# A new order of projection, transform and fold steps in the fourth block of every batch

### What is the reference?

```python
h = rms_norm(x, pre_g[l])
p = jnp.einsum('bsd,de->bse', h, w_in[l])
u_a, v_a, g_a, z_b, g_b = jnp.split(p, [D_A, 2 * D_A, 3 * D_A, 3 * D_A + D_B], axis=-1)
a = spatial_gating(gelu(u_a), gelu(v_a), w_s[l], b_s[l], ln_g[l], ln_b[l]) * jax.nn.silu(g_a)
    # v = layer_norm(v); mixed = w_s applied over the 128 positions of a chunk + b_s; u * mixed
b = fourier_mix(z_b, w_f[l], b_f[l]) * jax.nn.silu(g_b)
    # Re(FFT over sequence and over 128 channels of a group), then a 128x128 matrix per group
y = jnp.einsum('bse,ed->bsd', jnp.concatenate([a, b], axis=-1), w_out[l])
x = x + rms_norm(y, post_g[l])
```

### What was edited?

In the fourth block of a batch, `fold` goes from behind the first u group to the front of the block. The z groups and `zN` stand behind the third u group, where they stood behind the second gb group, and the fourth u group stands between `zN` and the first transform tile. Between the first tile and `B` there are seven projection groups, where there were five, and two of them stand between the second tile and the third. The broadcast of the row factors (`rb`) and the four `h` steps of the next block stay directly in front of the z groups, and so come behind the third u group. The last batch has no `rb` and `h` in its fourth block. The `x` steps keep their places. No arithmetic is changed.

```diff
@@ -107,10 +107,13 @@
                 tasks += gate
             else:
                 t = [tile(b, i) for i in range(5)]
-                tasks = v + u + gb[0:2] + z(n) + [("zN", b)]
-                tasks += t[0] + gb[2:3] + t[1] + gb[3:4] + t[2] + ga[0:1] + t[3] + ga[1:2] + t[4] + ga[2:3] + [("B", 16 * b + g) for g in range(4)] + ga[3:4] + gate
+
+                yield ("fold", n)
+                del at[4]
+                tasks = v + u[0:3] + z(n) + [("zN", b)] + u[3:4]
+                tasks += t[0] + gb[0:1] + t[1] + gb[1:3] + t[2] + gb[3:4] + t[3] + ga[0:1] + t[4] + ga[1:3] + [("B", 16 * b + g) for g in range(4)] + ga[3:4] + gate
                 if m < N:
-                    at[9] = [("rb", m)] + four("h", m)
+                    at[6] = [("rb", m)] + four("h", m)
                     at[15] = loads
                 at[18] = [("xr", 16 * b + p) for p in range(5)]
             yield from run(tasks, at)
```

### Where does the old version spend its time?

How to read it: one execution, slowest core, us unless ns; L and a number is a source line. 1 busy time by engine, 2 the same in 40 slices (tenths; PEclk the granted TensorE clock), 3 DMA queues, 4 the chain that set the end, 5 groups by cost and what they waited for, 6 DMA issues and landing times.

```text
span 900.5 us, 13333 instructions; the slowest of 8 cores (897.7 to 900.5 us)
## 1 busy us (share of the span) xinstructions
PE 828.2 (92%) x4368; PEld 426.0 (47%) x4368; DVE 570.9 (63%) x857; ACT 378.7 (42%) x762; POOL 263.0 (29%) x521
## 2 busy tenths in 40 slices
PE   4694998798999999998999999998999999998993
PEld 4443454354444554554444554554444554554441
DVE  0445367368887555568886564568887554549884
ACT  2241636452335555442335555452335555442331
POOL 0030222222344323222344323322344323312342
PEclk9997999999999999999999999999999999999998
DMA  8778286655486434445387424445486434004484
GB/s 235 232 242 230 74 237 188 189 145 182 138 283 235 141 95 140 147 128 182 116 297 255 140 71 164 140 132 194 142 284 233 140 95 140 1 1 141 154 281 174
DMA packets 44562, 151.61 MB, mean 168 GB/s; under 512 B 5488, under 2 KB 5648, under 8 KB 44368
## 3 DMA queue, kind: packets, MB, share of 16 engines
q1 hardware_dynamic: 35344, 117.47, 43.4%
q0 software_dynamic: 9152, 33.30, 9.3%
HBM read 117.16 MB, written 33.55 MB: 167 GB/s over the span
## 4 chain that ended last, share of the span: by engine, by line
PE 78%; DVE 8%; DMA 4%; issue 4%; POOL 2%; ACT 2%; SPq 1%; DVEq 0%; ACTq 0%; POOLq 0%
PE p_M L449 30%; PE p_M L581 25%; PE p_M L447 10%; PE p_M L500 6%; DMA s_T<-w_out 2%; PE p_M L564 2%; DVE s_H L745 2%; PE p_M L517 1%; PE p_M L460 1%; DMA s_xt<-xT 1%; DVE s_T L833 1%; PE p_M L475 1%; DVE s_T L828 1%; ACT s_xs L598 1%; DVE s_T L827 1%
## 5 line engine op out<-in xcount | busy, mean ns | idle before, releaser
L449 PE MATMUL p_M<-s_H,s_wi 128*128 128x512 bf16 x1536 | 350.2, 383 | 5.8 <-DVE s_H L745 4.8
L449 PEld LDWEIGHTS p_M<-s_H,s_wi 128*128 128x128 bf16 x1536 | 149.8, 98 | 190.6 <-issue 9.3
L890 POOL TENSOR_TENSOR s_gu<-s_gu,s_sga 128x512 bf16<-128x512 bf16 x64 | 73.7, 1152 | 260.9 <-ACT s_sga L656 260.9
L689 ACT ACTIVATE s_gv<-p_M 128x512 f32<-128x512 f32 x128 | 75.1, 592 | 156.3 <-PE p_M L581 156.3
L447 PE MATMUL p_M<-s_wi,s_H 128*128 128x512 bf16 x512 | 115.6, 384 | 6.7 <-ACT s_sga L656 5.6
L581 PE MATMUL p_M<-s_wo,s_sgb 128*128 128x512 bf16 x512 | 121.0, 379 | 0.0
L581 PE MATMUL p_M<-s_wo,s_gu 128*128 128x512 bf16 x512 | 120.9, 379 | 0.0
L745 DVE TENSOR_TENSOR s_H<-s_xt,p_M 128x1024 bf16<-128x1024 f32 x64 | 73.9, 1219 | 61.4 <-PE p_M L475 61.4
L850 DVE TENSOR_TENSOR s_zt<-p_M,s_postg 128x512 f32<-128x512 f32 x128 | 82.5, 686 | 38.9 <-ACT s_gv L689 37.2
L788 DVE SCALAR_TENSOR_TENSOR p_M<-p_M,s_cols,s_cst 128x512 f32<-128x512 f32 x64 | 48.1, 751 | 71.9 <-PE p_M L517 71.8
L447 PEld LDWEIGHTS p_M<-s_wi,s_H 128*128 128x128 bf16 x512 | 50.2, 99 | 66.4 <-issue 10.2
(11 more groups left out here) (94 smaller groups left out, 879.5 us busy)
## 6 DMA issues: line engine op xcount, KB each, us to landing
s_xt<-xT SPq DMA_DIRECT2D x64, 512.0 KB, 7.2
s_xs<-x SPq DMA_DIRECT2D x60, 512.0 KB, 7.5
s_he<-x SPq DMA_DIRECT2D x24, 512.0 KB, 5.6
s_ho<-x SPq DMA_DIRECT2D x24, 512.0 KB, 6.1
out<-s_he POOLq DMA_DIRECT2D x24, 512.0 KB, 4.1
out<-s_ho POOLq DMA_DIRECT2D x23, 512.0 KB, 5.3
s_vn<-x SPq DMA_DIRECT2D x16, 512.0 KB, 5.9
out<-s_vn POOLq DMA_DIRECT2D x16, 512.0 KB, 5.2
```

The costliest lines, as they stand in the source:

```text
L449: m = h.matmul(pm[:].rearrange("p (a c) -> p a c", a=2), lhsT=wi[:, k, c0 + 128 * j:c0 + 128 * (j + 1)], rhs=halves(Hn[:, k, :]), start=k ...
L689: h.activation(out=gv[j % 2][:], in_=pM[bank[kind, o, dh]][:], func=AF.Square, scale=1.0 / 32.0, accum_out=col(SSY, 2, o, dh))._wait_ge(mm ...
L890: h.tensor_tensor(out=gus, in0=gus, in1=sga[o % 2][:], op=ALU.mult)._wait_ge(sga_done, o + 1).then_inc(gm_done, 1)
```

### How fast was the old version?

| what | before |
|---|---|
| time, median of 3 runs (lowest to highest) | 903.88 us (902.44 to 905.75) |
| span of the profiled execution, slowest core | 900.5 us |
| spans of the 8 cores | 897.7 to 900.5 us |
| PE busy (TensorE matmul) | 828.2 us, 92% |
| DVE busy (VectorE) | 570.9 us, 63% |
| ACT busy (ScalarE) | 378.7 us, 42% |
| POOL busy (GpSimd) | 263.0 us, 29% |
| mean granted TensorE clock of the slowest core | 0.982 |

### What was predicted before the run?

TensorE was taken to bound the fourth block. From 903.9 us, 27 was added (22 of row-factor waits, 5 of slow clock) and 19 taken off (about 4.8 a batch), giving 912; it predicted 911.5 us, range 906 to 917.

### Faster or slower?

The kernel now needs 0.86% more time.

| what | before | after |
|---|---|---|
| time, median of the runs of this comparison | 904.15 us | 912.0 us |
| ratio, with its 95% interval | | 1.0086 (1.0066 to 1.0107) |
| span of the profiled execution, slowest core | 900.5 us | 911.2 us |
| PE busy, slowest core | 828.2 us | 834.1 us |
| mean granted TensorE clock, slowest core | 0.982 | 0.972 |

The change makes the kernel slower by 0.86%, some 7.8 us. Three runs after took 910.80, 911.27 and 912.73 us, and a fourth took 1010.81 us with the cores of one die slow; the ratio leaves that one out, and the median of the other three is 911.27 us where the table's 912.0 has all four. The spans of the eight cores are 904.6 to 911.2 us in the profiled execution, partly because the start-up of a core varies: its first fourth block began anywhere from 164.7 to 169.1 us.

What follows compares the result with a forecast made beforehand.

Steps and rivals of the forecast that it cites:

- The fold in front delays the factors: Fourth block: v statistics stand behind the fold on VectorE, so GpSimd's row factors come about 2.5 us later, at 395.5.
- a wait of 7.3 us: TensorE at the row-factor broadcast, reached at 388.3 with factors at 395.5; in three batches, 22 us in all.
- The slow clock behind the new wait: After the broadcast wait: if the clock falls as behind the B wait, 1.6 us each, 5 us more.
- The gain from the B wait: Fourth block, ahead of B: the wait of about 2.95 us a batch shrinks to some 0.7, so 2.2 goes.
- that from its clock: Matmul group behind the B wait: about 1.6 us of slow clock a batch goes with the wait.
- the wait of 0.95 ahead of the first tile: Fourth block: a u group covers the copy of zN, so 0.95 us a batch goes.
- The other side: Whole kernel: an end that is not slower; chances 0.04 faster and 0.10 within 0.3%.
- The strongest case: Clock stays up behind the broadcast wait, B wait goes entirely: 22 us come, 22 go, time 904 us.

### Why was the prediction right, and which of its sizes were off?

The prediction was 911.5 us, slower, and the measured time is 912.0. The direction and the mechanism held. Three of its terms were off in size and largely cancel, so that the total came within 0.5 us is luck.

**The main cause: TensorE waits for the next block's row factors.** The change brings TensorE to the broadcast of these factors three projection groups earlier, and it takes its instructions in order. The factors were ready only just in time before: GpSimd ended them at 393.01 us in the second batch, and TensorE started the broadcast 0.5 us later, without a wait:

```profile
393.51 0.61 PE L475 MATMUL p_M<-s_ident,s_rhl 128*128 128x128 bf16 x8
```

After the change TensorE stood 6.1 us there in the second batch and 6.2 in the third, and 6.3 to 8.0 in the first. With the broadcast and the `h` steps behind it moved behind the z groups and `zN`, and everything else left as changed, the kernel took 888.5 us where the changed one took 912.0. With the broadcast and these steps moved three groups earlier alone, in the kernel before, it took 925.7 where that one took 902.9. Both show the cause from its two sides.

**The fold in front delays the factors, but by half of what was said.** The prediction had them 2.5 us later, as the fold pushes the statistics of v back on VectorE and GpSimd takes the row factors behind the last of these, and from this a wait of 7.3 us (its own terms give 7.2). The statistics did start 2.5 us later. But from the block's first v matmul to the broadcast it is 18.4 us with the fold in front and 17.0 with the fold put back behind the first u group, so the delay of the factors is 1.3 us, and the wait was 6.1 to 6.2 in the second and third batch. The prediction left out that the fold used to run beside the last two GpSimd steps of the factors and made them slow. Before the change they took 0.47 and 1.07 us. The first of them, and the second operation of the fold:

```profile
391.39 0.47 POOL L879 CAST s_rhl<-s_stt 128x4 bf16<-128x4 f32 x1
...
391.73 1.22 DVE L764 TENSOR_TENSOR s_ho<-s_H 128x2048 bf16<-128x2048 bf16 x1
```

With the fold alone moved to the front of the kernel before, they take 0.19 and 0.20 us:

```profile
393.18 0.19 POOL L881 CAST s_rhl<-s_stt 128x4 bf16<-128x4 f32 x1
393.45 0.20 POOL L882 TENSOR_TENSOR s_rhl<-s_stt,s_rhl 128x4 bf16<-128x4 f32 x1
```

That gives back 1.15 us of the 2.5. The fold reads two operands in SBUF on VectorE while GpSimd reads there too. The Trainium skill, "SBUF — State Buffer", section "Who interferes with whom", says that such a VectorE instruction contends with a GpSimd instruction that reads SBUF; the trace agrees, with 1.07 us against 0.20. In it each of the two slow steps ends within 0.06 us of the VectorE operation beside it (391.86 and 391.81, 393.01 and 392.95).

The row factors start at 397.77, directly behind the last reciprocal root, because they stand behind it in GpSimd's instructions. The Trainium skill, "PSUM — Partial Sum Buffer", section "Engine vs sequencer instructions", says that the queues of ScalarE, VectorE and GpSimd are strict first in, first out; the trace agrees. That order is not the only tie, which the prediction did not see. The squares of x that the factors need were complete only 0.23 us earlier, at 397.54. ScalarE makes them behind its v groups, and there it had itself waited for VectorE's layer norm of v (`s_vn`):

```profile
391.60 0.60 ACT L651 ACTIVATE s_gv<-p_M 128x512 f32<-128x512 f32 x1 [4.97 <-DVE s_vn L781]
...
397.33 0.21 ACT L601 ACTIVATION_READ_ACCUMULATOR s_xs<-s_xs 128x1 f32 x1
```

So taking the row factors ahead of the root on GpSimd alone could bring them forward by at most some 0.2 us (an estimate from these rows; no run here tried it).

**The slow clock behind the new wait was sized too small.** The prediction took 1.6 us a wait, from the projection group behind the B wait (the wait of TensorE for the last piece of T, ahead of the first `B` group): 3.47 us, where a group within a row of six takes 1.75 (which gives 1.7). From the broadcast to the fourth u group TensorE took 9.48 us in the second batch (399.92 to 409.40), and the same work takes 6.7 at full clock, so it was 2.8 there. Over the 24 such blocks of the eight cores it was 1.3 to 2.9, 2.2 in the mean. Together the three waits and their clock cost 18.7 + 6.5 = 25 us (means of the cores, with the 0.9 us that they waited before taken off), where the prediction had 22 + 5 = 27.

**The gain from the B wait held, that from its clock did not.** The B wait fell from 2.95 to 0.73 us in all four batches, and the wait of 0.95 ahead of the first tile, for ScalarE's copy of `zN`, is gone: 2.2 and 0.95 a batch, as predicted. The reason is the one given: VectorE idles 1.31 us ahead of the third tile, whose transforms now start one group later:

```profile
420.60 0.43 DVE L808 TENSOR_TENSOR s_E<-p_M,s_E 128x257 f32<-128x257 f32 x1 [1.31 <-ACT s_E L666]
```

The last batch has these gains alone, and its fourth block went from 47.12 to 43.87 us. That is 3.3 us and not 4.8, because the slow clock behind the B wait, 1.6 us, was read in one block and counted in all four. Over the eight cores it shows in 15 of the 32 fourth blocks of the kernel before, which take 1.4 to 3.0 us longer from B to the output projection than the others, and in none after the change. So some 4 x 3.2 = 13 us and, with 15 of 32 x 4 x 1.7, another 3 us went, 16 in all and not 19. The terms so measured give 25 - 16 = 9 us of loss, the blocks of the profiled executions 8 to 9, and the timed runs 7.8.

**The other side was far off.** The strongest case that the prediction named for a kernel that is not slower asked that the clock stay up behind the new wait and that the B wait vanish entirely. Neither happened.

### What carries over to other kernels?

When one list of steps sets the order on all engines, pulling matmul groups forward pulls the steps between them forward too, and one of these can come ahead of its input. Before such a change, note for each step that rides along when its input was ready, and how much later than that the matmul engine took it up. Here that slack was 0.5 us and the step was pulled by three groups of 1.75. The reordering itself was worth 14 us (888.5 against 902.9) once the one late operand was left at about its old distance from the start of the block, so an experiment that moves each rider by itself pays more than a verdict on the whole.

### What did the runs show of the hardware that was not expected?

- An idle time of TensorE of 2.95 us was followed by the lower clock level in only some of the blocks, 15 of 32 on the eight cores of one execution, with the same work around it. Two waits of 3.69 us ahead of the last v group of the first batch went either way: the group then took 1.89 us on one core, in the kernel with the broadcast behind `zN`, and 3.57 on another, in the kernel before. Behind all 83 waits of 4.6 to 8.0 us in the fourth blocks, over four kernels, the lower level was there. One block of one core does not give the price of a wait.
- Two GpSimd operations on 128x4 elements take 0.19 and 0.20 us alone and 0.47 and 1.07 beside a bf16 VectorE operation with two inputs in SBUF. The one of 1.21 us ahead of them, which starts before the fold does, takes the same time with and without it. Taking the fold out of their way gave back 1.15 us on the path that TensorE waited for.
